# A Mamba-style scan between weight-streaming matmuls: a pair's outputs moved into the break in which the next pair's x is turned

## The diff under test

outputs(p) leaves its own break in the z unit and goes into the break of the following x unit in which x of the next pair is turned, behind that turning. For a group's last pair but one that is unit b of the next group (or gate 0), and for the group's last pair nothing moves (unit c, or gate 1). So 12 of the 16 outputs move; the z1 units of groups 1 to 3 keep their break for the mean square. `xdt` gets a second buffer, so `scale_x(p)` waits for outputs(p - 2) only. On VectorE `finish` goes from ahead of `low` z_j to behind `scale_x`.

```diff
--- before.py
+++ after.py
@@ -2539,6 +2539,7 @@
     moved, pair_decay, sq, rstd = sb("moved", [P, S]), sb("pair_decay", [P, S]), sb("sq", [P, S]), sb("rstd", [P, S])
     mask = sb("mask", [P, P])
     rows, pair_rows = sb("rows", [P, 2, 2, S]), sb("pair_rows", [P, 2, S])
+    xdt = (xdt, sb("x_dt_odd", [P, NT, P]))
     y_low, early = y_split
     early_hi, early_lo = sem("early_hi"), sem("early_lo")
     px, pst, pb, pn, pd, po = (ps(n) for n in ("px", "pst", "pb", "pn", "pd", "po"))
@@ -2630,7 +2631,7 @@
             pe.wait_ge(weighed, p + 1)
             for t in range(NT):
                 for h in range(2):
-                    mm = pe.matmul(pd[64 * h:64 * h + 64, at(t)], xdt[:, t, SSD_P * h:SSD_P * (h + 1)],
+                    mm = pe.matmul(pd[64 * h:64 * h + 64, at(t)], xdt[p % 2][:, t, SSD_P * h:SSD_P * (h + 1)],
                                    m[:, h, at(t)], start=True, stop=True)
             mm.then_inc(diag_done, 1)
 
@@ -2653,17 +2654,17 @@
                 unit("c", i)
                 unit("x0", i, between({3: [(turn_b, i)]}))
             else:
-                unit("b", i, between({0: [(turn_x, p - 1)], 6: [(make_states, p - 1)]}))
+                unit("b", i, between({0: [(turn_x, p - 1), (outputs, p - 2)], 6: [(make_states, p - 1)]}))
                 unit("c", i, between({5: [(outputs, p - 1)]}))
                 unit("x0", i, between({3: [(turn_b, i)]}))
             unit("z0", i, between({5: [(c_by_b, i)]}))
             unit("x1", i, between({0: [(turn_x, p)], 6: [(make_states, p)]}))
-            unit("z1", i, between({5: [(mean_square, i - 1), (outputs, p)] if i > 0 else [(outputs, p)]}))
+            unit("z1", i, between({5: [(mean_square, i - 1)]} if i > 0 else {}))
             for j in range(2, GP):
-                unit(f"x{j}", i, between({0: [(turn_x, p + j - 1)], 6: [(make_states, p + j - 1)]}))
-                unit(f"z{j}", i, between({5: [(outputs, p + j - 1)]}))
+                unit(f"x{j}", i, between({0: [(turn_x, p + j - 1), (outputs, p + j - 2)], 6: [(make_states, p + j - 1)]}))
+                unit(f"z{j}", i)
         p = GP * G
-        unit("gate", 0, between({0: [(turn_x, p - 1)], 6: [(make_states, p - 1)]}))
+        unit("gate", 0, between({0: [(turn_x, p - 1), (outputs, p - 2)], 6: [(make_states, p - 1)]}))
         unit("gate", 1, between({5: [(outputs, p - 1)]}))
         unit("gate", 2)
         unit("gate", 3, between({5: [(mean_square, G - 1)]}))
@@ -2833,14 +2834,14 @@
         def scale_x(p):
             i, j = divmod(p, GP)
             dve.wait_ge(turned, p + 1)
-            if p > 0:
-                dve.wait_ge(diag_done, p)
-            dve.tensor_tensor(by_head(xdt[:]), by_head(px[:].rearrange("p (t l) -> p t l", t=NT)), rate(i, j, DT, NT),
+            if p > 1:
+                dve.wait_ge(diag_done, p - 1)
+            dve.tensor_tensor(by_head(xdt[p % 2][:]), by_head(px[:].rearrange("p (t l) -> p t l", t=NT)), rate(i, j, DT, NT),
                               ALU.mult).then_inc(x_dt, 1)
             dve.wait_ge(x_dt, p + 1)
             if p > 0:
                 dve.wait_ge(state_raw, p)
-            dve.tensor_tensor(by_head(xend[:]), by_head(xdt[:, 0:3]), rate(i, j, TO_END, 3), ALU.mult).then_inc(x_end, 1)
+            dve.tensor_tensor(by_head(xend[:]), by_head(xdt[p % 2][:, 0:3]), rate(i, j, TO_END, 3), ALU.mult).then_inc(x_end, 1)
 
         def make_states(p):
             i, j = divmod(p, GP)
@@ -2902,12 +2903,12 @@
                 convolve(f"x{j}", i)
                 low(f"x{j}", i)
                 cut(p + j)
-                if j > 0:
-                    finish(p + j - 1)
                 low(f"z{j}", i)
                 if j == 0:
                     mask_cb(i)
                 scale_x(p + j)
+                if j > 0:
+                    finish(p + j - 1)
                 make_states(p + j)
                 weigh(p + j)
                 if p + j > 0:
```

## What the kernel has to compute

```
xbc = silu(depthwise_causal_conv(xbc, w, bias));  xs, bm, cm = split(xbc)
dt = softplus(dt_raw + dt_bias);  a = -exp(A_log)
y_diag = einsum(cb * exp(segsum(a dt)), xs * dt)         # inside a chunk of 128 tokens
states = einsum(bm, decay to the chunk's end, xs * dt)   # what a chunk hands on
y_off  = einsum(cm, states of the chunks before, decay)  # from the chunks before
y = y_diag + y_off + D * xs;  y = rmsnorm(y * silu(z)) per group of 512 features
```

## Where the time went without the edit

| | us |
|---|---|
| Median of 3 runs (2573.19 to 2573.7) | 2573.6 |
| Profiled execution | 2574.91 |
| Its span | 2573.1 |
| TensorE busy in the span | 2544.2 (99%) |
| VectorE, ScalarE, GpSimd busy | 1415.2, 1165.7, 105.5 |

### Profiler output for the unedited kernel

One profiled execution on the slowest core, in us unless ns is written; L12 is line 12 of the kernel. 1 busy time (PEld: TensorE's weight loads), 2 busy tenths in 40 slices (PEclk: granted clock), 3 DMA queues, 4 the chain that ended last, 5 costly groups with the idle time before them and its releaser, 6 DMA issues. The chain is left out here.

```text
span 2573.1 us, 35704 instructions
## 1 busy us (share of the span) xinstructions
PE 2544.2 (99%) x12650; PEld 2120.0 (82%) x12650; DVE 1415.2 (55%) x2517; ACT 1165.7 (45%) x2207; POOL 105.5 (4%) x85
## 2 busy tenths in 40 slices
PE   9999999999999999999999999999999999999998
PEld 7887878888888888888988888888788988888887
DVE  8555464444443344443755666787755655644425
ACT  6445554343333233333656555767643544433323
POOL 0000000010000000000000000111100101000001
PEclk9999999999999999999999999999999999999999
DMA  3222122222222332223522224343333422222234
GB/s 130 74 77 74 66 66 82 97 91 98 98 98 91 98 98 98 97 94 117 156 74 74 74 76 133 110 131 107 102 115 106 132 82 99 89 93 96 96 98 129
DMA packets 138937, 252.14 MB, mean 98 GB/s; under 512 B 15568, under 2 KB 26832, under 8 KB 138688
## 3 DMA queue, kind: packets, MB, share of 16 engines
q1 hardware_dynamic: 138816, 250.52, 30.1%
HBM read 248.30 MB, written 2.16 MB: 97 GB/s over the span
## 5 line engine op out<-in xcount | busy, mean ns | idle before, releaser
L172 ACT ACTIVATE w_hi<-w_raw 128x512 fp32r<-128x512 f32 (+2 forms) x890 | 506.1, 616 | 987.7 <-PE acc L219 981.1
L217 PE MATMUL acc<-h_hi,w_hi 128*128 128x512 f32 (+1 forms) x2184 | 865.4, 396 | 4.9 <-DVE w_lo L183 2.1
L219 PE MATMUL acc<-h_hi,w_lo 128*128 128x512 f32 (+1 forms) x2184 | 845.1, 387 | 0.0
L218 PE MATMUL acc<-h_lo,w_hi 128*128 128x512 f32 (+1 forms) x2168 | 838.4, 387 | 0.0
L183 DVE TENSOR_TENSOR w_lo<-w_raw,w_hi 128x512 fp32r<-128x512 f32 (+2 forms) x890 | 578.8, 692 | 391.8 <-ACT w_hi L172 387.8
L217 PEld LDWEIGHTS acc<-h_hi,w_hi 128*128 128x128 f32 x2184 | 410.7, 188 | 99.1 <-issue 13.1
L219 PEld LDWEIGHTS acc<-h_hi,w_lo 128*128 128x128 f32 x2184 | 410.5, 188 | 84.5
L218 PEld LDWEIGHTS acc<-h_lo,w_hi 128*128 128x128 f32 x2168 | 407.9, 188 | 81.7 <-issue 2.9
L217 PE MATMUL acc<-9_hid_hi,w_hi 128*128 128x512 f32 (+1 forms) x440 | 152.9, 348 | 0.1
L218 PE MATMUL acc<-9_hid_lo,w_hi 128*128 128x512 f32 (+1 forms) x440 | 152.6, 347 | 0.0
L219 PE MATMUL acc<-9_hid_hi,w_lo 128*128 128x512 f32 (+1 forms) x440 | 152.6, 347 | 0.0
(11 more groups left out here) (453 smaller groups left out, 3448.3 us busy)
## 6 DMA issues: line engine op xcount, KB each, us to landing
w_raw<-in_w_gu SPq DMA_DIRECT2D x264, 256.0 KB, 2.7
w_raw<-in_w_down SPq DMA_DIRECT2D x120, 256.0 KB, 2.7
w_raw<-in_w_ssd SPq DMA_DIRECT2D x80, 256.0 KB, 3.0
w_raw<-in_w_swa SPq DMA_DIRECT2D x56, 256.0 KB, 2.7
w_raw<-in_w_gla SPq DMA_DIRECT2D x48, 256.0 KB, 2.7
w_raw<-in_w_da SPq DMA_DIRECT2D x48, 256.0 KB, 2.7
w_raw<-in_w_ssd_out SPq DMA_DIRECT2D x48, 256.0 KB, 2.7
w_raw<-in_w_xa SPq DMA_DIRECT2D x48, 256.0 KB, 2.7
```

The lines of the kernel that those rows point to most:

```text
L172: c.nc.scalar.activation(c.w_hi[:, k % 2, cols], c.raw[:, k % 2, cols], ACT.Copy).then_inc(c.hi_done, 1)
L217: pe.matmul(out, hi, x_hi[:, j, cols], start=first, stop=False)
L218: pe.matmul(out, hi, x_lo[:, j, cols], start=False, stop=False)
L219: return pe.matmul(out, lo, x_hi[:, j, cols], start=False, stop=final)
```

## Expected

TensorE, busy 99%, was taken to bound the kernel. Terms -0.2 - 3.5 + 5.6 + 0.4 = +2.3 us, plus 1.6 for the clock, gave 2578.8 us profiled, a median of 2577.5 us, range 2574.3 to 2581.2.

## On the chip

Change in run time: +0.18%.

| | before | after |
|---|---|---|
| Median of 15 runs each | 2573.69 us | 2578.66 us |
| Lowest and highest | 2572.74, 2575.18 | 2577.46, 2580.5 |
| Profiled execution, its span | 2574.91, 2573.1 | 2579.32, 2577.5 |

The ratio is 1.0018, 95% interval 1.0011 to 1.0026: slower beyond doubt, by just under the 0.2% of the text above, and 1.2 us from the forecast of 2577.5.

The account below looks back on a forecast made before the run.

Parts of the forecast that it names:

- `x_to_end` earlier: States breaks of the scan: TensorE's waits for `x_to_end` all go, 4 x 0.74 + 5 x 0.1 = -3.5 us.
- Merging: Outputs and turning share one break: 12 breaks saved at 0.01 to 0.02 us each, -0.2 us.
- The cover of z3: z3 of groups 1 to 3: VectorE's chain still takes 8.19 us, TensorE loses the outputs' cover, 3 x 1.87 = +5.6 us.
- Nearly late elsewhere: z3 of group 0 and z2 of groups 1 to 3: 0.1 us lost in each, +0.4 us, bounds 0 and 1.5.
- Waits that change hands: x_dt's second buffer, later y, ScalarE's square and SyncE's weight loads: no cost, bound 1.5 us.
- The clock: Behind the three new 2.5 us waits of TensorE: one fall to the lower clock, +1.6 us, bounds 0 to 4.8.
- the 1.78 us of the earlier trace rows: TensorE's idle stretch just ahead of the clock's fall at 1288 to 1292 us; the new waits were forecast longer.
- The rival without a fall: Behind the three new waits the clock never falls: 2575.9 us, chance 0.25.
- late `x_to_end`: Rival in the x units: `x_to_end` stays late, +5.8 us, 2579.4 us without a fall; chance 0.07.
- vanished `w_lo` wait: Rival at z3's end: x3's convolution starts some 3 us earlier, the wait goes, -6.1 us, 2567.5 us; chance 0.06.

Follow-up runs that it names:

- e1: The kernel before with only VectorE's part of the change, finish behind scale_x, the outputs staying in the z unit; 2570.77 us.
- e7: The changed kernel with the last of each group's three moved outputs put back into z3; 2570.71 us.
- e6: The changed kernel with each normed_output moved a group later, to behind low c (or low of gate 1); 2568.07 us.
- e2: The changed kernel with finish back ahead of low z, so only TensorE's part and the second buffer; 2583.28 us.
- e3: The changed kernel with the four normed_output instructions moved to between finish and make_states in unit x3; 2572.96 us.
- e10: The changed kernel with one of the four normed_output instructions moved a group later, behind low c; 2575.01 us.

## Looking back

### Why the prediction was right

*`x_to_end` earlier, -3.5*: shown, 3.6 us by the starts of the 16 states breaks, in the changed kernel and in e1.

*Merging, -0.2*: it is 0. The 0.01 us for a break came out of a difference of rounded starts; the 64-column steps stay, as said.

*The cover of z3, +5.6*: shown, 8.18 us against 8.19, 2.70 against 0.8 us of standing still, and by undoing it from either side, with e7 and e6.

*Nearly late elsewhere, +0.4*: 0.3 by measure. Behind z3 of group 0 the next unit's first two matmuls come 0.05 and 0.08 us late. Behind z2 of groups 1 to 3 `w_lo` is just in time (its first half ends at 1677.10 in group 1, the unit starts at 1677.29), and only the second matmul is 0.07 late.

*Waits that change hands, 0*: nothing of it shows.

By measure these terms come to -3.6 + 0 + 5.65 + 0.35 = +2.4 us, where +2.3 was forecast, and the profiles differ by 4.0 - 1.6 = 2.4 in the scan: nothing is left over.

*The clock, +1.6*: the one term that was probably sized too small. The profiled executions of the changed kernel and of e2, with the same three waits, have one fall each, as forecast. But the median is 5.0 us up, 2.6 more than the other terms (2.8 by the table): over the runs about 1.7 falls are paid rather than 1. The interval of the ratio, 1.9 us to either side, doesn't exclude just one. That each extra wait is longer than the 1.78 us of the earlier trace rows was the right sign. The rival without a fall gave 2575.9 us, below every one of the 15 runs. The rule that I had beside it, from the Trainium skill ("TensorE: Matmul & The Clock Gate", HAM oscillation), by which the clock falls only behind idle gaps longer than any in this kernel, fails with it: the clock fell behind a wait of 2.55 us. The rivals of a late `x_to_end` and of a vanished `w_lo` wait are refuted by the profile; e2 shows what the first would have looked like.

So the mechanism of the forecast held, term by term. That the number of falls came out near one was a guess between nothing and three, and luck; and that the change counts as within 0.2% hangs on 0.04 us, since 2578.7 would have been slower by the prediction's own measure.

### What to carry to other kernels

Work put into a stream is also cover: before moving it out of a stretch, find out which other engine's chain ends last there, and take the length of that chain from the timeline, not the length of the wait, since the wait already has the cover taken off. Where a chain sets such a time, move what isn't needed out of it (here four instructions whose result is wanted only a group later) into a stretch in which neither the engine nor its neighbours are busy. And count a long wait of TensorE dearer than its length: against e6 the changed kernel stands still 7.9 us longer and loses 10.7.

### What the runs showed of the hardware that I had not expected

- VectorE's instructions with two operands in SBUF take up to 2.4 times as long while GpSimd's product runs: 1.77 for 0.74 us (e3), 2.11 for 1.29 for the two of `w_lo` (e2), 1.46 for 1.22 for m, which overlaps in part (e1). x_dt, which reads PSUM, took its usual 0.68 us beside the product (e2). In e3 the two slowed instructions ended 0.55 us behind the product that ran beside them (1682.65 against 1682.11 us, 1684.35 against 1683.79), as if each had waited for its end; no run tests that. Where GpSimd's work lands was worth more than the order of VectorE's own.
- The fall of the clock near 1289 us is not in every execution: it is in the profiles of before, after, e7 and e10, and in none of the other eight. It shifts all that follows by 1.6 us and is part of the 2.4 us over which the runs of one kernel spread; so stretches should be compared by their own starts and ends.
